# The opening of an eight-core decoder layer: weight halves first, block 4 by halves, positions fetched later

## The chip, the cores and the metric

The program runs on all 8 cores of one Trainium2 chip, and each core computes 128 of the 1024 tokens. The metric is the time on the device, in microseconds, of the slowest core: the median over several runs. Lower is better.

## The reference

One decoder layer on x of 1024 tokens x 1024 channels, all in fp32:

```
x += 1/2 * SwiGLU_1(RMSNorm(x))
h  = RMSNorm(x)
q, k, v, C, B, u, g_attn, g_conv = split(h @ W_in)
a  = SlidingWindowGQA(q, k, v; window 128, sinks, T5 relative bias of positions)
c  = B * conv3_causal(C * u)
x += (sigmoid(g_attn) * a + sigmoid(g_conv) * c) @ W_out
x += CrossAttn(RMSNorm(x), RMSNorm(mem))
x += 1/2 * SwiGLU_2(RMSNorm(x))
out = RMSNorm(x)
```

The first SwiGLU opens the program: `(silu(h @ W_gate) * (h @ W_up)) @ W_down`, with 2816 hidden channels.

## The kernel before

Every core holds two tiles of 128 tokens: its own, and the 128 before them (the halo), which the attention window and the convolution need. All weights come from HBM as a stream of blocks of 128 x 1024 fp32 (512 KB), in the order in which they are used; `stream()` lists the steps. A product in fp32 is made of three products of fp32r operands: every factor is split into a high half (rounded) and a low half (the rest), and high x high, high x low and low x high are summed in PSUM (`three`, L485 to L487). For each block ScalarE therefore makes the high half (`ACT.Copy` into `wsp[..., 0, :]`, L873) and VectorE the low half (a subtraction into `wsp[..., 1, :]`, L1149). TensorE follows with the products.

The five engines run lists written out by hand, and wait on semaphores for each other: `high_made` counts blocks whose high half is made, `low_made` those with a low half, `block_done` those whose products are done. `raw` has 8 places for blocks as they arrive, `wsp` 6 for split ones. SP asks for a block as soon as its place in `raw` is free.

The first SwiGLU goes by chunks of 256 hidden channels. Chunk 0 is blocks 0 to 3, chunk 1 is blocks 4 to 7; each block has two halves (kt even and odd) of 128 input channels, and each half is multiplied with both token tiles. Then TensorE transposes the activations of chunk 0 (`turn_act`, L554), for which ScalarE's SiLU (L937) and VectorE's `act` (L1308) must be done; these need the root mean square of x.

In the opening SP asks for eight pieces `begin` first (kt 0 to 7: 256 columns of transposed x and half a weight block each, 384 KB; L386), then blocks 4 to 7 (L377), then x itself (`xs`, 1 MB, L391), then blocks 8 to 11. ScalarE asks for the small constants `held` (gains and tables, L906). For each kt ScalarE makes the high half of x times the gain (`high`, L882), then that of the weights (L914); VectorE the low half of x (`low`, L1161), then that of the weights (L1200). `half_high` and `half_low` count the even kt, `high_made` and `low_made` the odd ones, with which a block is whole. TensorE waits for both low halves, then makes the three products for either token tile. Before this it runs 15 warm-up products (L643).

GpSimd (POOL) asks for the positions `ipos` (128 x 387 integers) when `high_made` is 2 (L414), then prepares the bias table. VectorE, when block 5's low half is made, waits for the positions in `split_positions` (L1218 and L1221), with blocks 6 and 7 between its steps; then `square_halo` (L1226) squares the halo's x, ScalarE takes the root (L922), VectorE the reciprocal (L1168).

The wait in VectorE's list, unchanged by the diff:

```
def split_positions():
    e.wait_ge(pos_in, 16)
    step(...)            # ihigh, ilow
    keep(SPLIT + 1)      # low half of block 6
    step(...)            # fhigh, flow
    keep(SPLIT + 2)      # low half of block 7
```

Of the kernel before, what the change touches and what calls it, by code (L numbers as in the profile page):

```python
# [16 lines left out]
HALF = 512  # L17
DT, MT = D // P, M // P
# [19 lines left out]
TAB_PARTS = 3  # L38

RAW, SPLIT = 8, 6  # L40
WARM_UP = 15


def stream():
# [94 lines left out]
def hs(h):  # L139
    return slice(h * HALF, (h + 1) * HALF)  # L140
# [6 lines left out]
def build(nc, x, mem, memT, weights, consts, places, final_gain, out):  # L147
    with ExitStack() as ctx:
# [3 lines left out]
        def sem(name):  # L152
            return ctx.enter_context(nc.semaphore(name))
# [63 lines left out]

        raw_in = [sem(f"raw_in{n}") for n in range(RAW)]
        first_in = [sem(f"first_in{kt}") for kt in range(DT)]
        half_high, half_low = sem("half_high"), sem("half_low")  # L220
        ahead_in = [sem(f"ahead_in{n}") for n in range(len(AHEAD_PAIRS))]
        high_made = sem("high_made")
# [70 lines left out]
        def early(kt):  # L293
            return first[:, kt, 0:2 * P]
# [4 lines left out]
        def laid(n, count):  # L299

            at = DT * P * SLICE + (n - HALVED) * P * BLOCK
            return weights[at:at + count * P * BLOCK].rearrange("(a p n) -> p a n", a=count, p=P)

        def lows(n):
            return low_made, SPLIT_NO[n] + 1
# [61 lines left out]
        @block.sync  # L367
        def _(sp):
            def fetch(k):

                if k >= RAW:
                    n = RING[k - RAW]
                    if n in WHOLE:
                        sp.wait_ge(block_done, n + 1)
                    else:
                        sp.wait_ge(*lows(n))
                sp.dma_start(raw[:, k % RAW:k % RAW + 1, :], laid(RING[k], 1)).then_inc(raw_in[k % RAW], 16)  # L377

            def fetch_ahead(k):
                sp.wait_ge(block_done, END[("mk", 5)])  # L380
                n = 2 * AHEAD_PAIRS[k]
                sp.dma_start(ahead[:, 2 * k:2 * k + 2, :], laid(n, 2)
                             ).then_inc(ahead_in[k], 16)

            for kt in range(DT):
                sp.dma_start(first[:, kt, :], weights[kt * P * SLICE:(kt + 1) * P * SLICE].rearrange("(p n) -> p n", p=P)  # L386
                             ).then_inc(first_in[kt], 16)
            for k, n in enumerate(RING):
                fetch(k)
                if n == RAW - 1:  # L390
                    sp.dma_start(xs[:, :, :], x).then_inc(x_in, 16)  # L391
                if n in AHEAD_AT:
                    fetch_ahead(AHEAD_AT.index(n))
            sp.wait_ge(scaled_out[0], 1)
            sp.dma_start(out[:, hs(0)], result[:, hs(0)]).then_inc(out_done, 16)
            sp.wait_ge(out_done, 32)

        @block.gpsimd
        def _(pool):
# [10 lines left out]
            pool.affine_select(out=ident[:, :], in_=ident[:, :], compare_op=ALU.not_equal, fill=1.0,  # L410
                               base=0, pattern=[[-1, P]], channel_multiplier=1).then_inc(made_consts, 1)

            pool.wait_ge(high_made, 2)
            pool.dma_start(ipos[:, :], places).then_inc(pos_in, 16)  # L414
            pool.wait_ge(const_in, 16)
            rest = (tab, tab_rest[:, 0, :], tab_rest[:, 1, :])
# [65 lines left out]
        def _(pe):  # L482
# [9 lines left out]
            def both(src, kt, cols):  # L492
                return [src[:, part, kt, cols] for part in range(2)]

            def rows(step, blocks, outs, tokens, source, norm=None, in_the_middle=None):

                for b in blocks:
                    n = block_at(step, b)
                    if n >= HALVED:
                        pe.wait_ge(*lows(n))  # L500
                    for k in range(2):
                        kt = 2 * b + k
                        if n < HALVED:
                            pe.wait_ge(*((half_low, n + 1), lows(n))[k])
                        if norm is not None:
                            pe.wait_ge(h_low, channel(norm, kt))
                        for o, cols in zip(outs, tokens):
                            ins = three(o, both(source, kt, cols), parts(n, k * HALF, (k + 1) * HALF),
                                        kt == 0, kt == DT - 1)
                        if k == 0 and in_the_middle:  # L510
                            in_the_middle()
                    ins.then_inc(block_done, 1)
# [348 lines left out]
        def _(e):  # L861
# [44 lines left out]
            e.dma_start(held[:, :], consts).then_inc(const_in, 16)  # L906
            e.wait_ge(made_consts, 2)
            e.activation(junk[:, 0:1], ones[:, 0:1], ACT.Copy)
            e.wait_ge(const_in, 16)
            for kt in range(2 * HALVED):  # L910
                n, k = divmod(kt, 2)
                e.wait_ge(first_in[kt], 16)
                high(0, kt, early(kt))
                e.activation(wsp[:, n, 0, hs(k)], early_half(n, k), ACT.Copy).then_inc((half_high, high_made)[k], 1)  # L914
            emitted = HALVED
            keep(RAW)
            e.wait_ge(x_in, 16)
            e.activation(junk[:, :], xs[:, 1, :], ACT.Square, accum_out=ss[:, 1:2]).then_inc(squared, 1)
# [220 lines left out]
        def _(e):  # L1139
# [55 lines left out]
            e.memset(epst[:, :], EPS).then_inc(eps_made, 1)  # L1195
            for kt in range(2 * HALVED):
                n, k = divmod(kt, 2)
                low(0, kt, early(kt))
                e.wait_ge((half_high, high_made)[k], n + 1)
                e.tensor_tensor(wsp[:, n, 1, hs(k)], early_half(n, k), wsp[:, n, 0, hs(k)].bitcast(F32), ALU.subtract  # L1200
                                ).then_inc((half_low, low_made)[k], 1)
            emitted = HALVED
            keep(SPLIT)

            steps = 0
# [409 lines left out]
```

## Time and profile before

| | us |
|---|---|
| median of 3 runs (lowest to highest) | 500.58 (500.31 to 500.87) |
| span of the profiled execution, slowest core (6) | 498.1 |
| spans of the eight cores | 495.3 to 498.1 |
| TensorE busy on core 6 | 484.8 (97%) |
| VectorE busy | 350.5 (70%) |
| ScalarE busy | 314.8 (63%) |

The profile is of one execution; the page gives its span from the first to the last instruction, 498.1 us, and no whole time of its own, and the runs' times lie 2.2 to 2.8 us above that span. Times within the profile count from the span's start. A row of the timeline has start, duration, engine, line, operation, output<-input and, in brackets, how long the engine was idle before and what ended that. PE is TensorE, DVE is VectorE, ACT is ScalarE; L485 is line 485 of the kernel before.

### The profile page before, as it was taken

To read this page: it belongs to the slowest core of one execution; us is meant where nothing else is said; L and a number is where in the kernel's file an instruction comes from. 1 tells how busy PE (TensorE), PEld (TensorE's weight loads), DVE (VectorE), ACT (ScalarE), POOL (GpSimd) and SP (SyncE) were. 2 spreads that over 40 slices of the span, in tenths; PEclk is the share of its full clock that TensorE was granted. 3 is DMA by queue.
4 is the path that set the end of the run, shared out by engine and by line. 5 is a ranking of instruction groups with operands and counts; after the bars stand their busy time and mean duration, and the time that the engine had idled before them with its cause. 6 is when DMAs were issued, how large, how long until landed. Compare 5 with 4: busy or idle time off the path is not lost.

```text
span 498.1 us, 8487 instructions; the slowest of 8 cores (495.3 to 498.1 us)
## 1 busy us (share of the span) xinstructions
PE 484.8 (97%) x2680; PEld 409.9 (82%) x2680; DVE 350.5 (70%) x447; ACT 314.8 (63%) x452; POOL 41.3 (8%) x75
## 2 busy tenths in 40 slices
PE   7999999999999999999999999999999999999994
PEld 6778888888888888988999888988888868888883
DVE  3679764765977567664335978986933979998893
ACT  4676344437545434584257898768764899888773
POOL 0203210110110000011121001200001000000001
PEclk9999999999999999999999999999999999999999
DMA  7996998645645755539486998999899999988951
GB/s 218 326 339 197 268 334 288 197 141 215 230 131 192 250 155 217 178 113 309 168 249 207 299 321 284 276 345 346 237 332 340 335 309 335 321 287 236 320 206 42
DMA packets 34874, 125.67 MB, mean 252 GB/s; under 512 B 4176, under 2 KB 4304, under 8 KB 34448
## 3 DMA queue, kind: packets, MB, share of 16 engines
q1 hardware_dynamic: 31632, 114.57, 69.1%
q0 software_dynamic: 2912, 10.23, 7.7%
q8 instruction: 23, 0.38, 0.3%
q10 hardware_dynamic: 288, 0.34, 0.2%
q14 instruction: 19, 0.16, 0.1%
HBM read 124.53 MB, written 0.59 MB: 251 GB/s over the span
## 4 chain that ended last, share of the span: by engine, by line
PE 92%; DMA 3%; ACT 1%; issue 1%; DVE 1%; SPq 1%; ACTq 0%; DVEq 0%
PE bank L485 26%; PE bank L487 26%; PE bank L486 25%; PE bank L526 6%; DMA raw<-in_weights 3%; PE bank L554 2%; PE bank L716 1%; PE bank L592 1%; SPq L386 1%; PE bank L702 1%; PE bank L610 1%; PE bank L691 1%; PE bank L821 1%; PE bank L802 1%; ACT wsp L873 1%
## 5 line engine op out<-in xcount | busy, mean ns | idle before, releaser
L873 ACT ACTIVATE wsp<-raw 128x1024 fp32r<-128x1024 f32 x188 | 196.3, 1059 | 94.5 <-PE bank L487 78.1
L1149 DVE TENSOR_TENSOR wsp<-raw,wsp 128x1024 fp32r<-128x1024 f32 x188 | 222.0, 1225 | 15.8 <-ACT wsp L873 14.7
L485 PE MATMUL bank<-wsp,hT 128*128 128x512 f32 x376 | 149.1, 397 | 4.1 <-DVE wsp L1200 2.2
L487 PE MATMUL bank<-wsp,hT 128*128 128x512 f32 x376 | 146.7, 390 | 0.0
L486 PE MATMUL bank<-wsp,hT 128*128 128x512 f32 x376 | 146.4, 389 | 0.0
L485 PEld LDWEIGHTS bank<-wsp,hT 128*128 128x128 f32 x376 | 70.6, 188 | 20.3 <-issue 6.6
L487 PEld LDWEIGHTS bank<-wsp,hT 128*128 128x128 f32 x376 | 70.6, 188 | 15.1
L486 PEld LDWEIGHTS bank<-wsp,hT 128*128 128x128 f32 x376 | 70.7, 188 | 13.8
L485 PE MATMUL bank<-wsp,actT 128*128 128x512 f32 x132 | 53.4, 404 | 0.0
L487 PE MATMUL bank<-wsp,actT 128*128 128x512 f32 x132 | 51.6, 391 | 0.0
L486 PE MATMUL bank<-wsp,actT 128*128 128x512 f32 x132 | 51.4, 390 | 0.0
L1308 DVE SCALAR_TENSOR_TENSOR act<-bank,rstd,sil 128x256 f32<-128x256 f32 x33 | 14.9, 479 | 26.8 <-ACT sil L937 26.0
L526 PE MATMUL bank<-hF,raw 128*128 128x130 f32 x256 | 30.0, 275 | 0.0
L526 PEld LDWEIGHTS bank<-hF,raw 128*128 128x128 f32 x256 | 29.2, 190 | 0.1
L487 PEld LDWEIGHTS bank<-wsp,actT 128*128 128x128 f32 x132 | 24.8, 188 | 5.5
L486 PEld LDWEIGHTS bank<-wsp,actT 128*128 128x128 f32 x132 | 24.9, 188 | 4.7
L485 PEld LDWEIGHTS bank<-wsp,actT 128*128 128x128 f32 x132 | 24.8, 188 | 4.5
L937 ACT ACTIVATE sil<-bank,rstd 128x256 f32<-128x256 f32 x33 | 14.4, 471 | 15.4 <-PE bank L487 15.3
L1262 DVE SCALAR_TENSOR_TENSOR hot<-rep,held,inrange 128x1024 bf16<-128x1024 bf16 x8 | 10.3, 1283 | 18.6 <-PE bank L592 18.5
L403 POOL DMA_DIRECT2D rep<-rel_dram x32 | 15.8, 500 | 81.5 <-DVE hot L1262 78.0
L485 PE MATMUL bank<-memhT,wsp 128*128 128x256 f32 x64 | 18.5, 289 | 0.0
L486 PE MATMUL bank<-memhT,wsp 128*128 128x256 f32 x64 | 18.1, 283 | 0.0
(187 smaller groups left out, 516.7 us busy)
## 6 DMA issues: line engine op xcount, KB each, us to landing
raw<-in_weights SPq DMA_DIRECT2D x204, 512.0 KB, 8.0
begin<-in_weights SPq DMA_DIRECT2D x8, 384.0 KB, 8.9
ahead<-in_weights SPq DMA_DIRECT2D x3, 1024.0 KB, 12.1
rep<-rel_dram POOLq DMA_DIRECT2D x32, 64.0 KB, 5.6
xs<-in_x SPq DMA_DIRECT2D x1, 1024.0 KB, 20.1
begin<-in_mem POOLq DMA_DIRECT2D x1, 1024.0 KB, 11.6
begin<-in_memT POOLq DMA_DIRECT2D x1, 1024.0 KB, 16.3
ahead_bias<-in_weights POOLq DMA_DIRECT2D x1, 1024.0 KB, 13.1
```

The costliest lines, as they stand in the source:

```text
L386: sp.dma_start(first[:, kt, :], weights[kt * P * SLICE:(kt + 1) * P * SLICE].rearrange("(p n) -> p n", p=P)).then_inc(first_in[kt], 16)
L403: pool.dma_start(rep[32 * g:32 * g + 32, r % 2, :], bass.AP(rel_dram, (g * KEYS // 4 + r * KPR) * P, [[0, 32], [1, KPR * P]])).then_inc(re ...
L485: pe.matmul(o, lhs[0], rhs[0], start=start, stop=False)
L486: pe.matmul(o, lhs[0], rhs[1], start=False, stop=False)
L487: return pe.matmul(o, lhs[1], rhs[0], start=False, stop=stop)
L526: ins = pe.matmul(o[:, 0:CONV_TOK], come(block)[:, kt * P:(kt + 1) * P], hF[:, kt, :], start=kt == 0, stop=kt == DT - 1)
L554: ins = pe.transpose(turn_bank(f)[:, k * W + i * P:k * W + (i + 1) * P], act[:, c % 2, i, k * P:(k + 1) * P], ident[:, :])
L873: e.activation(wsp[:, slot(n), 0, :], come(n), ACT.Copy).then_inc(high_made, 1)
L937: e.activation(sil[:, c % 2, i, :], gu_bank(f, c, i)[:, 0:FC], ACT.Silu, scale=rstd[:, 3 if f else 0, t:t + 1]).then_inc(silu_done, 1)
L1149: e.tensor_tensor(wsp[:, slot(n), 1, :], come(n), wsp[:, slot(n), 0, :].bitcast(F32), ALU.subtract).then_inc(low_made, 1)
L1262: e.scalar_tensor_tensor(out=hot[:, :, :].rearrange("p k q -> p (k q)"), in0=rep[:, r % 2, :], scalar=lim[:, 1:2], in1=inrange[:, :], op0= ...
L1308: e.scalar_tensor_tensor(out=act[:, c % 2, i, :], in0=gu_bank(f, c, i)[:, FC:], scalar=rstd[:, 3 if f else 0, t:t + 1], in1=sil[:, c % 2, ...
```

## The change

All edits lie in the opening:

- 12 warm-up products instead of 15.
- ScalarE makes a kt's high weight half ahead of x's high half, and waits for `held` only behind the first weight half; VectorE likewise makes the low weight half ahead of x's low half.
- TensorE, for blocks 0 to 4 (`halves`), makes high x high for both token tiles when the two high halves are there, then high x low weights, then low x high, with a wait ahead of each pair.
- Block 4 is fetched, split and multiplied by halves of 512 columns (`HALVED_TOO`): two DMAs, two copies, two subtractions.
- `ipos` is asked for when `high_made` is 5 instead of 2.

```
-WARM_UP = 15
+WARM_UP = 12
+HALVED_TOO = 4
...
-                sp.dma_start(raw[:, k % RAW:k % RAW + 1, :], laid(RING[k], 1)).then_inc(raw_in[k % RAW], 16)
+                if RING[k] == HALVED_TOO:
+                    sp.dma_start(raw[:, k:k + 1, hs(0)], laid(RING[k], 1)[:, :, hs(0)]).then_inc(first_half_in, 16)
+                    sp.dma_start(raw[:, k:k + 1, hs(1)], laid(RING[k], 1)[:, :, hs(1)]).then_inc(raw_in[k], 16)
+                else:
+                    sp.dma_start(raw[:, k % RAW:k % RAW + 1, :], laid(RING[k], 1)).then_inc(raw_in[k % RAW], 16)
...
-            pool.wait_ge(high_made, 2)
+            pool.wait_ge(high_made, HALVED_TOO + 1)
             pool.dma_start(ipos[:, :], places).then_inc(pos_in, 16)
...
+            def halves(n, b, outs, tokens, source):
+                for k in range(2):
+                    kt = 2 * b + k
+                    high, low = parts(n, k * HALF, (k + 1) * HALF)
+                    pe.wait_ge(*((half_high, n + 1), (high_made, n + 1))[k])
+                    if n < HALVED:
+                        pe.wait_ge(h_high, channel(0, kt))
+                    for o, cols in zip(outs, tokens):
+                        pe.matmul(o, source[:, 0, kt, cols], high, start=kt == 0, stop=False)
+                    pe.wait_ge(*((half_low, n + 1), (low_made, n + 1))[k])
+                    for o, cols in zip(outs, tokens):
+                        pe.matmul(o, source[:, 0, kt, cols], low, start=False, stop=False)
+                    if n < HALVED:
+                        pe.wait_ge(h_low, channel(0, kt))
+                    for o, cols in zip(outs, tokens):
+                        ins = pe.matmul(o, source[:, 1, kt, cols], high, start=False, stop=kt == DT - 1)
+                return ins
...
-            e.wait_ge(const_in, 16)
             for kt in range(2 * HALVED):
                 n, k = divmod(kt, 2)
                 e.wait_ge(first_in[kt], 16)
+                e.activation(wsp[:, n, 0, hs(k)], early_half(n, k), ACT.Copy).then_inc((half_high, high_made)[k], 1)
+                if kt == 0:
+                    e.wait_ge(const_in, 16)
                 high(0, kt, early(kt))
-                e.activation(wsp[:, n, 0, hs(k)], early_half(n, k), ACT.Copy).then_inc((half_high, high_made)[k], 1)
-            emitted = HALVED
+            n = HALVED_TOO
+            for k in range(2):
+                e.wait_ge(*((first_half_in, 16), come_in(n))[k])
+                e.activation(wsp[:, n, 0, hs(k)], come(n)[:, hs(k)], ACT.Copy).then_inc((half_high, high_made)[k], 1)
+            emitted = HALVED_TOO + 1
             keep(RAW)
```

VectorE's list has the same edit with its subtraction. Only the order in the opening moves. On ScalarE, from its first copy of a weight half to the last of the opening, before (L882 is x's high half, L914 the weights', L873 a whole block):

```order
L882 ACTIVATE hT<-begin,held 128x256 [waits first_in7]
L914 ACTIVATE wsp<-begin 128x512
L873 ACTIVATE wsp<-raw 128x1024 [waits raw_in0]
L873 ACTIVATE wsp<-raw 128x1024 [waits raw_in1]
L873 ACTIVATE wsp<-raw 128x1024 [waits raw_in2,block_done]
L873 ACTIVATE wsp<-raw 128x1024 [waits raw_in3,block_done]
L918 ACTIVATE junk,ss<-xs 128x1024 [waits x_in]
```

and now, from kt 7 on (L908 is x's high half, L938 and L945 the weights', L899 a whole block):

```order
L938 ACTIVATE wsp<-begin 128x512 [waits first_in7]
L908 ACTIVATE hT<-begin,held 128x256
L945 ACTIVATE wsp<-raw 128x512 [waits first_half_in]
L945 ACTIVATE wsp<-raw 128x512 [waits raw_in0]
L899 ACTIVATE wsp<-raw 128x1024 [waits raw_in1]
L899 ACTIVATE wsp<-raw 128x1024 [waits raw_in2,block_done]
L899 ACTIVATE wsp<-raw 128x1024 [waits raw_in3,block_done]
L949 ACTIVATE junk,ss<-xs 128x1024 [waits x_in]
```

The two copies of block 4 stand where one stood; with the second of them `high_made` becomes 5. On VectorE, from kt 7 to the reciprocal, before:

```order
L1161 SCALAR_TENSOR_TENSOR hT<-begin,held,hT 128x256 [waits h_high]
L1200 TENSOR_TENSOR wsp<-begin,wsp 128x512 [waits high_made]
L1149 TENSOR_TENSOR wsp<-raw,wsp 128x1024 [waits high_made] x2
L1218 TENSOR_SCALAR ihigh<-ipos 128x387 [waits pos_in]
L1219 TENSOR_SCALAR ilow<-ipos 128x387
L1149 TENSOR_TENSOR wsp<-raw,wsp 128x1024 [waits pos_step,high_made]
L1221 CAST fhigh<-ihigh 128x387
L1221 CAST flow<-ilow 128x387
L1149 TENSOR_TENSOR wsp<-raw,wsp 128x1024 [waits pos_step,high_made]
L1226 SCALAR_TENSOR_TENSOR sil,ss<-xs 128x1024 [waits x_in]
L1168 RECIPROCAL rstd<-rstd 128x2 [waits rooted]
```

and now:

```order
L1230 TENSOR_TENSOR wsp<-begin,wsp 128x512 [waits high_made]
L1192 SCALAR_TENSOR_TENSOR hT<-begin,held,hT 128x256 [waits h_high]
L1236 TENSOR_TENSOR wsp<-raw,wsp 128x512 [waits half_high]
L1236 TENSOR_TENSOR wsp<-raw,wsp 128x512 [waits high_made]
L1180 TENSOR_TENSOR wsp<-raw,wsp 128x1024 [waits high_made]
L1254 TENSOR_SCALAR ihigh<-ipos 128x387 [waits pos_in]
L1255 TENSOR_SCALAR ilow<-ipos 128x387
L1180 TENSOR_TENSOR wsp<-raw,wsp 128x1024 [waits pos_step,high_made]
L1257 CAST fhigh<-ihigh 128x387
L1257 CAST flow<-ilow 128x387
L1180 TENSOR_TENSOR wsp<-raw,wsp 128x1024 [waits pos_step,high_made]
L1262 SCALAR_TENSOR_TENSOR sil,ss<-xs 128x1024 [waits x_in]
```

Block 4's subtraction is now two; `ihigh`, which waits for the positions, stands between block 5 and block 6 as before. On TensorE the first half block, before:

```order
L643 MATMUL bank<-ones 128x128 x14
L485 MATMUL bank<-wsp,hT 128x512 [waits half_low,h_low]
L486 MATMUL bank<-wsp,hT 128x512
L487 MATMUL bank<-wsp,hT 128x512
L485 MATMUL bank<-wsp,hT 128x512
```

and now:

```order
L669 MATMUL bank<-ones 128x128 x11
L510 MATMUL bank<-wsp,hT 128x512 [waits half_high,h_high]
L510 MATMUL bank<-wsp,hT 128x512
L513 MATMUL bank<-wsp,hT 128x512 [waits half_low]
L513 MATMUL bank<-wsp,hT 128x512
L517 MATMUL bank<-wsp,hT 128x512 [waits h_low]
L517 MATMUL bank<-wsp,hT 128x512
```

The number of products is the same; only their order and waits differ.

## Rows read from the trace of the kernel before

**Rows 1.** Cores: span, mean granted TensorE clock.
```profile
core 2: 495.3 us, clock 0.999
...
core 6: 498.1 us, clock 0.999
```
**Rows 2.** Windows, core 6: busy time (instructions) of each engine in a stretch, clock, DMA.
```profile
100.00:200.00 100.00, 100.00 (x567) 82.53 (x567) 68.69 (x87) 49.00 (x58) 5.89 (x12) 1.00 0.58 192
```
**Rows 3.** Timeline of TensorE: first product and L554 of core 6, L554 of core 2.
```profile
8.41 0.47 PE L485 MATMUL bank<-wsp,hT 128*128 128x512 f32 x1 [1.58 <-DVE wsp L1200]
...
33.74 0.63 PE L554 MATMUL bank<-ident,act 128*128 128x128 f32 x4 [1.08 <-DVE act L1308]
...
31.29 0.63 PE L554 MATMUL bank<-ident,act 128*128 128x128 f32 x4 [0.25 <-DVE act L1308]
```
**Rows 4.** Chain of waits, core 6, opening: start, us, what.
```profile
21.72 1.07 ACT wsp L873
...
24.25 0.47 PE bank L485
24.73 0.23 PE bank L486
...
32.72 0.31 DVE act L1308
```
**Rows 5.** Timeline of VectorE, core 6.
```profile
24.03 0.35 DVE L1218 TENSOR_SCALAR ihigh<-ipos 128x387 int32<-128x387 int32 x1
...
24.82 1.23 DVE L1149 TENSOR_TENSOR wsp<-raw,wsp 128x1024 fp32r<-128x1024 f32 x1 [0.17 <-DVE ilow L1219]
...
26.76 1.23 DVE L1149 TENSOR_TENSOR wsp<-raw,wsp 128x1024 fp32r<-128x1024 f32 x1 [0.17 <-DVE flow L1221]
28.19 1.23 DVE L1226 SCALAR_TENSOR_TENSOR sil<-xs 128x1024 f32<-128x1024 f32 x1 [0.20 <-DMA xs<-in_x]
```
**Rows 6.** DMA, core 6, 0 to 60 us: busy tenths; issues, KB, us to landing.
```profile
DMA  0299999999999999999999999897930187999999
...
xs<-in_x SPq DMA_DIRECT2D x1, 1024.0 KB, 20.1
...
rel_dram<-near POOLq DMA_DIRECT2D x1, 64.0 KB, 3.6
```
**Rows 7.** Timeline of ScalarE, core 6.
```profile
6.33 0.51 ACT L882 ACTIVATE hT<-begin,held 128x256 fp32r<-128x256 f32 x1 [3.27 <-DMA held<-in_consts]
...
11.63 0.61 ACT L914 ACTIVATE wsp<-begin 128x512 fp32r<-128x512 f32 x1
...
18.24 1.06 ACT L873 ACTIVATE wsp<-raw 128x1024 fp32r<-128x1024 f32 x1 [0.46 <-DMA raw<-in_weights]
```
**Rows 8.** Timelines, core 6: GpSimd's issue of the positions, SP's of x.
```profile
12.90 0.71 POOL L414 DMA_DIRECT2D ipos<-in_places  x1 [11.00 <-ACT wsp L914]
...
7.98 0.71 SPq L391 DMA_DIRECT2D xs<-in_x  x1
```
**Rows 9.** Landing: positions on cores 6 and 7; final gain on core 6.
```profile
DMA to landing us min/median/max: 8.6/8.6/8.6
...
DMA to landing us min/median/max: 7.2/7.2/7.2
...
DMA to landing us min/median/max: 9.1/9.1/9.1
```
**Rows 10.** The page's list of DMA issues, core 6.
```profile
ahead_bias<-in_weights POOLq DMA_DIRECT2D x1, 1024.0 KB, 13.1
```
**Rows 11.** Windows, core 6 (columns as in rows 2).
```profile
1.50:4.00 2.50, 2.45 (x11) 2.48 (x12) 0.00 (x0) 1.49 (x2) 0.29 (x1) 1.00 0.57 157
...
5.00:6.00 1.00, 1.00 (x11) 1.00 (x10) 0.00 (x0) 0.00 (x0) 0.00 (x0) 1.00 0.91 180
...
491.70:494.00 2.30, 0.05 (x1) 0.00 (x0) 1.48 (x4) 1.38 (x5) 0.91 (x1) 1.00 0.00 0
...
496.60:498.10 1.50, 0.00 (x0) 0.00 (x0) 0.00 (x0) 0.00 (x0) 0.00 (x0) 0.51 0.33 124
```

More of the change, by code:

```diff
@@ L219, in build @@
         first_in = [sem(f"first_in{kt}") for kt in range(DT)]
+        first_half_in = sem("first_half_in")
         half_high, half_low = sem("half_high"), sem("half_low")
@@ L498, in rows @@
                     n = block_at(step, b)
-                    if n >= HALVED:
-                        pe.wait_ge(*lows(n))
+                    if n <= HALVED_TOO:
+                        ins = halves(n, b, outs, tokens, source)
+                        ins.then_inc(block_done, 1)
+                        continue
+                    pe.wait_ge(*lows(n))
                     for k in range(2):
                         kt = 2 * b + k
-                        if n < HALVED:
-                            pe.wait_ge(*((half_low, n + 1), lows(n))[k])
                         if norm is not None:
@@ L1197, in _ @@
                 n, k = divmod(kt, 2)
-                low(0, kt, early(kt))
                 e.wait_ge((half_high, high_made)[k], n + 1)
@@ L1201, in _ @@
                                 ).then_inc((half_low, low_made)[k], 1)
-            emitted = HALVED
+                low(0, kt, early(kt))
+            n = HALVED_TOO
+            for k in range(2):
+                e.wait_ge((half_high, high_made)[k], n + 1)
+                e.tensor_tensor(wsp[:, n, 1, hs(k)], come(n)[:, hs(k)], wsp[:, n, 0, hs(k)].bitcast(F32), ALU.subtract
+                                ).then_inc((half_low, low_made)[k], 1)
+            emitted = HALVED_TOO + 1
             keep(SPLIT)
```

## The prediction

> **What bounds the kernel now.** I read the cores first [rows 1]: all run at a granted clock of 0.999, and core 6 is the slowest, with 498.1 us. The median of the three runs is 500.58 us, 2.5 us more than this span; I work on the span and carry the difference over. For the middle, one line is enough [rows 2]: TensorE is busy for 100 of 100 us. What the change can move is therefore the moment from which TensorE runs without a stop, and that lies in the opening. The timeline shows it [rows 3]: at 33.74 us TensorE, idle for 1.08 us, begins the transposes of chunk 0's activations (L554). Call this moment T. From T to the end are 464.4 us on core 6 (498.1 - 33.7); on core 2, whose T is 31.29 us, 464.0 us (495.3 - 31.3). What delays T by a microsecond delays the end by one.
>
> What sets T? The chain of waits [rows 4] goes through block 5: ScalarE's copy, once its DMA is there, at 21.72, TensorE at 24.25; and it comes to `act` at 32.72. That last step I don't follow. `act` waits only for a count of four blocks, done long before, and for SiLU; the chain takes the last event of a shared semaphore. VectorE's own rows [rows 5] give another cause. x, asked for at 7.98 [rows 8], takes 20.1 us [rows 6] and is there at 28.1. At 28.19 VectorE squares the halo tokens; root, reciprocal, ScalarE's table load for SiLU, SiLU and `act` follow, each waiting for the one before: 33.74 - 28.19 = 5.55 us from the square to T. So block 5 could come earlier today and T would stay.
>
> **Part one: products earlier.** Copying the weight half ahead of x's, and beginning with high by high, lets TensorE begin when two copies are done instead of four operations. Before, the first product stands at 8.41 [rows 3]. Afterwards it needs x's high half, which still waits for the gains (`held`) and so still begins at 6.33 and takes 0.51 us [rows 7]: some 6.9 us, 1.5 us earlier. The 12 warm-up products end before that. Their three missing ones cost nothing as long as TensorE has slack before T, and it has. Block 4 by halves adds one DMA on SP, one copy on ScalarE and one subtraction on VectorE, all before block 5 is there; TensorE can begin on its first half before its second has landed. All of this makes blocks 0 to 4 end earlier. None of it makes x land earlier, so I count 0 for T.
>
> **Part two: positions later.** The DMA of `ipos` (193.5 KB, POOL) moves from `high_made` 2 to 5, that is, from behind kt 3's weight copy to behind the copy of block 4's second half. Nothing else is queued behind it on POOL but five small operations on `tab`, first wanted by the bias rounds. But VectorE waits for it (`pos_in`) in a place that the change leaves alone: behind block 5's low half and ahead of block 6's. Today this is free: issued at 12.90 [rows 8], landed 8.6 us later [rows 9] at 21.5, wanted at 24.03 [rows 5], 2.5 us to spare.
>
> When would it land now?
> - Block 4's copy begins at 18.24 today, just after a wait for its DMA [rows 7]. The second half cannot come before that, but for what `ipos` itself delayed it (its packets came about then; I allow 0.5 us). A half copy takes 0.61 us: done at 18.85.
> - From the end of kt 3's copy (11.63 + 0.61 = 12.24) to the issue at 12.90 are 0.66 us. The new issue: 19.5 us.
> - From issue to landing: 7.2 us on core 7 and 8.6 us on core 6 [rows 9], the extremes of the eight. These are for the same bytes with full queues. Bounds outside: 3.6 us for `rel_dram`, issued on POOL at 40.6, when the engines of the DMA have little to do (in the row of tenths, 1.5 us each, the 28th to 32nd; from the 3rd on it was 9s) [rows 6], and 13.1 us for a transfer of 1,024 KB [rows 10]. `gfin`, 512 KB from the same queue in a full stretch, took 9.1 us [rows 9]. From 23 us on it shares the engines with x, whose rows are 8 KB against 4 KB of a block. I take 9.0 us, nearest to core 6's own and to `gfin`: landed at 28.5.
>
> **What the wait costs.** From `ihigh` to the halo's square VectorE needs 3.96 us (24.03 to the end of block 7's low half, 26.76 + 1.23) [rows 5]; x is there by then. With the 5.55 us after it T becomes landing + 9.5 us = 38.0, against 33.74: +4.3 us. Is VectorE really last? TensorE wants block 6's low half, which is ready 2.0 us after the landing (26.05 - 24.03), at 30.5. Blocks 6 and 7 are 2 blocks x 2 halves x 2 token tiles x 3 products = 24 products, one every 0.23 us [rows 4], 5.5 us: done at 36.0, before 38.0. So VectorE is last, and TensorE idles twice: ahead of block 6 (its 12 products for block 5, which begin at 24.25 today, take 2.7 us and end by 27 at the latest, earlier if block 5 lands earlier: 3.5 us or more) and 2 us ahead of T.
>
> The sum: parts one, block 4 and warm-up 0; the positions' wait +4.3 us. The span goes from 498.1 to 502.4, the time from 500.58 to 504.8 us (+0.85%).
>
> One rule of the Trainium skill speaks for an earlier landing. Its page "DMA: Bandwidth & Descriptors" (section "Anatomy of one DMA — SWDGE (gpsimd) path") puts a transfer of this queue at about 2.0 us plus bytes over 436 GB/s; an estimate by that page is 2.5 us here, which would land the positions at 22.0 and make the whole wait vanish, for 500.6 us. The trace doesn't agree where the queues are full: 7.2 to 8.6 us [rows 9].
>
> **The rivals.**
> - *The positions land in time* (no change). By 24.2 us T is what x makes it, 33.74, and the time 500.6 us. That needs at most 4.7 us from issue to landing. For it: 3.6 us with quiet queues [rows 6]. Against it: SP has all of blocks 5 to 11 and x outstanding at that time, and no core was below 7.2. The page just named stands for this one. Chance 0.06.
> - *The chain of waits is right* (faster). If block 5's landing sets T after all, and the positions, no longer beside it, give it back what separated it from block 4 (copies at 18.24 and 21.72, 3.5 us for 512 KB, about twice its share), T drops by the excess, some 1.5 us: 499.1 us. It decides this way only if the positions also land by about 22.5 us. Chance 0.05.
> - *The clock falls as well* (slower still). TensorE's idle stretch before block 6, 3.5 us or more, is longer than any other inside the run. At the end of core 6's run the last product stands at 491.7 us, and the granted clock, still 1.00 up to 494.0, is at 0.51 from 496.6 on, which is 1.2 GHz instead of 2.4 [rows 11]. At the start warm-up products pass at 11 in 2.5 us and soon after at 11 in 1.0 us [rows 11]: the low level, and the high one (the clock's column reads 1.00 in both, but the pace tells them apart). Were all 24 products at the low level, at twice 0.23 us each, they would take 11.0 us and TensorE would be last: 30.5 + 11.0 = 41.5, +7.8 us. Were the clock back after some 3.5 us of work, as at the start, the loss of 1.8 us would vanish in the 2 us of slack. Between these, or with positions that land after 11 us rather than 9: 507 to 508.5 us. Chance 0.12. The Trainium skill's page "TensorE: Matmul & The Clock Gate" (section "What's actually happening") has the idle engine throttled and activity releasing it, which is the direction of this rival.
> - *The change doesn't do what it says.* The order of instructions shows the copies, products and halves where the diff puts them; I give this nothing.
>
> **How the numbers follow.** The forecast, slower by the positions' wait, has 0.77: with 7.2 us to the landing and block 4 half a microsecond earlier, T is 35.7, +2.0 us, 502.5; with 11 us, +6.3 us, 506.9. The likeliest value is 504.8 us. A range of 502.3 to 507.5 us takes in the forecast and the lower part of the clock rival, and leaves out the two in which the landing is early. A difference under 0.2% (1 us) can't be told from none here. Faster by more than that: 0.05; within it: 0.06; slower: 0.89.
>
> **What would show it.** In the profile of the changed kernel, right: `ipos` issued near 19.5 us and landing some 9 us later; VectorE idle for 4 to 6 us before `ihigh`, put down to the DMA of `ipos`; TensorE's first product near 6.9, an idle stretch of 3.5 us or more before block 6, then about 2 us before T near 38, and 464 us from T to the end. Wrong: `ihigh` directly behind block 5's low half with T at 33 or earlier (rival one or two); granted clock of 0.5 in a stretch around 30 us and TensorE, not `act`, last before T (rival three); a middle in which TensorE idles would mean that the shift isn't passed on.

## The result and the profile after

The changed kernel takes 505.12 us (median of 6 runs, 504.4 to 507.29) where the kernel before, beside it on the same chip, takes 500.73 us (6 runs, 500.12 to 502.24): a ratio of 1.0087, with a 95% interval of 1.0064 to 1.011. The profiled execution took 505.3 us. In some executions of the experiments below the cores of one die ran at a lower granted clock and took some per cent longer; every ratio and mean leaves these out, which leaves two executions of the kernel with a later x and four to eleven of each of the others there. As before, T is the moment at which TensorE begins the transposes of chunk 0's activations, L580 in the changed kernel.

The cores first, against [rows 1]: all are slower, and the mean granted clock is 0.990 to 0.995. Before it was 0.996 to 0.999 (0.999 on the two cores of [rows 1], but not on all eight).

```profile
core 4: 499.5 us, clock 0.995
...
core 6: 503.8 us, clock 0.991
```

In the middle nothing has changed. In the windows view of core 6 (columns as in [rows 2]) TensorE is still busy for 100 of 100 us; around 30 us, where it was at full clock, it now isn't:

```profile
28.00:30.00 2.00, 0.00 (x0) 0.00 (x0) 0.39 (x2) 0.65 (x2) 0.00 (x0) 1.00 0.95 343
...
32.00:34.00 2.00, 2.00 (x5) 1.57 (x6) 1.83 (x3) 0.00 (x0) 0.00 (x0) 0.50 1.04 291
...
38.00:40.00 2.00, 2.00 (x11) 1.56 (x10) 1.82 (x6) 2.00 (x3) 0.00 (x0) 1.00 0.75 178
100.00:200.00 100.00, 100.00 (x579) 82.60 (x579) 67.59 (x87) 49.03 (x60) 5.88 (x12) 1.00 0.62 202
```

Read the counts beside the clock: at 0.50 five or six products pass in 2 us, at 1.00 eleven. The timeline of GpSimd on core 6 shows the issue of the positions, against [rows 8]:

```profile
20.83 0.71 POOL L420 DMA_DIRECT2D ipos<-in_places  x1 [18.92 <-ACT wsp L945]
```

and the view of the tile `ipos` its landing, against [rows 9]:

```profile
DMA to landing us min/median/max: 8.7/8.7/8.7
```

VectorE's timeline on core 6 (columns as in [rows 5]) shows who pays. `ihigh`, which stood directly behind block 5's low half, now has 6.23 us of idle time in front of it; the halo's square behind it, which waited for x before, waits for nothing but its turn:

```profile
21.99 1.38 DVE L1180 TENSOR_TENSOR wsp<-raw,wsp 128x1024 fp32r<-128x1024 f32 x1 [1.02 <-ACT wsp L899]
29.61 0.36 DVE L1254 TENSOR_SCALAR ihigh<-ipos 128x387 int32<-128x387 int32 x1 [6.23 <-DMA ipos<-in_places]
...
33.49 1.22 DVE L1262 SCALAR_TENSOR_TENSOR sil<-xs 128x1024 f32<-128x1024 f32 x1
...
38.01 0.88 DVE L1344 SCALAR_TENSOR_TENSOR act<-bank,rstd,sil 128x256 f32<-128x256 f32 x2 [0.57 <-ACT sil L968]
```

TensorE's timeline on core 6, against [rows 3]: an earlier first product, 5.28 us of idle time ahead of block 6, products that begin 0.43 us apart instead of 0.23, and L580 (T) with no idle time before it.

```profile
7.31 0.70 PE L510 MATMUL bank<-wsp,hT 128*128 128x512 f32 x2 [0.43 <-ACT hT L908]
...
31.78 0.76 PE L491 MATMUL bank<-wsp,hT 128*128 128x512 f32 x1 [5.28 <-DVE wsp L1180]
32.34 0.63 PE L492 MATMUL bank<-wsp,hT 128*128 128x512 f32 x1
32.77 0.63 PE L493 MATMUL bank<-wsp,hT 128*128 128x512 f32 x1
...
39.95 0.60 PE L580 MATMUL bank<-ident,act 128*128 128x128 f32 x4
```

The chain of waits of core 6, against [rows 4], now tells this story itself: block 4's copies, the issue, the landing, block 6's low half, TensorE.

```profile
18.89 0.61 ACT wsp L945
19.54 0.64 ACT wsp L945
...
20.83 8.68 DMA ipos<-in_places
30.41 1.24 DVE wsp L1180
31.78 0.76 PE bank L491
```

The same reading on all eight cores, from their timelines and their granted clock (us; "low clock" is the stretch around 30 us in which it was 0.50):

| core | `ipos` issued | to landing | `ihigh` | `act` ends | T | low clock | T to the end |
|---|---|---|---|---|---|---|---|
| 0 | 18.51 | 7.7 | 26.34 | 35.62 | 36.76 | 27.44 to 34.26 | 463.6 |
| 1 | 19.88 | 8.5 | 28.43 | 37.72 | 37.86 | 30.75 to 34.17 | 463.7 |
| 2 | 20.59 | 8.0 | 28.65 | 37.93 | 38.87 | 29.27 to 36.10 | 463.6 |
| 3 | 20.21 | 7.8 | 28.09 | 37.37 | 37.78 | 27.65 to 34.48 | 463.6 |
| 4 | 18.60 | 7.5 | 26.20 | 35.48 | 35.62 | 29.76 to 33.17 | 463.8 |
| 5 | 19.80 | 8.5 | 28.39 | 37.68 | 37.83 | 30.41 to 33.82 | 463.8 |
| 6 | 20.83 | 8.7 | 29.61 | 38.88 | 39.95 | 30.49 to 37.32 | 463.8 |
| 7 | 18.91 | 7.3 | 26.35 | 35.63 | 36.74 | 27.35 to 34.17 | 463.8 |

Two things stand in it. `ihigh` to the end of `act` is 9.27 to 9.29 us on every core: what the landing costs VectorE is passed on whole. And T follows `act` by 0.14 or 0.15 us on cores 1, 4 and 5, but by 0.4 to 1.1 us on the other five, those with the longer low clock: there TensorE was last. In the mean of the eight cores this adds 0.5 us to the 0.14 of a hand-over.

### The profile page after: what moved, and what is told of

It is laid out like the page before. It is cut to its first block, busy times and chain, and to the rows that moved or that the text cites. A ratio compares the mean times of both kernels' runs of the same rounds, so it can differ in the third digit from the quotient of the medians.

```text
span 503.8 us, 8499 instructions; the slowest of 8 cores (499.5 to 503.8 us)
## 1 busy us (share of the span) xinstructions
PE 487.6 (97%) x2674; PEld 411.8 (82%) x2674; DVE 350.1 (70%) x448; ACT 314.3 (62%) x453; POOL 41.1 (8%) x75
## 4 chain that ended last, share of the span: by engine, by line
PE 91%; DMA 4%; ACT 2%; DVE 1%; issue 1%; SPq 1%; ACTq 0%; DVEq 0%; POOLq 0%
PE bank L491 26%; PE bank L493 25%; PE bank L492 25%; PE bank L552 6%; DMA raw<-in_weights 3%; DMA ipos<-in_places 2%; PE bank L580 1%; PE bank L742 1%; PE bank L618 1%; SPq L392 1%; PE bank L728 1%; PE bank L636 1%; PE bank L717 1%; PE bank L847 1%; PE bank L828 1%
## 5 line engine op out<-in xcount | busy, mean ns | idle before, releaser
L899 ACT ACTIVATE wsp<-raw 128x1024 fp32r<-128x1024 f32 x187 | 195.2, 1059 | 93.8 <-PE bank L493 82.1
L491 PE MATMUL bank<-wsp,hT 128*128 128x512 f32 x356 | 142.2, 399 | 6.8 <-DVE wsp L1180 6.8
L493 PE MATMUL bank<-wsp,hT 128*128 128x512 f32 x356 | 139.9, 393 | 0.0
L492 PE MATMUL bank<-wsp,hT 128*128 128x512 f32 x356 | 139.6, 392 | 0.0
L491 PEld LDWEIGHTS bank<-wsp,hT 128*128 128x128 f32 x356 | 67.6, 190 | 21.8 <-issue 8.4
L493 PEld LDWEIGHTS bank<-wsp,hT 128*128 128x128 f32 x356 | 67.4, 189 | 14.5
L492 PEld LDWEIGHTS bank<-wsp,hT 128*128 128x128 f32 x356 | 67.7, 190 | 13.3
L1298 DVE SCALAR_TENSOR_TENSOR hot<-rep,held,inrange 128x1024 bf16<-128x1024 bf16 x8 | 10.3, 1284 | 18.6 <-PE bank L618 18.5
L491 PE MATMUL bank<-memhT,wsp 128*128 128x256 f32 x64 | 18.5, 289 | 0.0
## 6 DMA issues: line engine op xcount, KB each, us to landing
xs<-in_x SPq DMA_DIRECT2D x1, 1024.0 KB, 18.5
```

The source lines that it names most:

```text
L491: pe.matmul(o, lhs[0], rhs[0], start=start, stop=False)
L492: pe.matmul(o, lhs[0], rhs[1], start=False, stop=False)
L493: return pe.matmul(o, lhs[1], rhs[0], start=False, stop=stop)
L899: e.activation(wsp[:, slot(n), 0, :], come(n), ACT.Copy).then_inc(high_made, 1)
L1298: e.scalar_tensor_tensor(out=hot[:, :, :].rearrange("p k q -> p (k q)"), in0=rep[:, r % 2, :], scalar=lim[:, 1:2], in1=inrange[:, :], op0= ...
```

## The experiments

**Theory**: the positions' late landing holds VectorE, in order, and with it the whole chain to T; the rest of the change is worth nothing at T. **Rivals**: something else in the change costs the time (products by halves, block 4, warm-up); the lower clock makes up a good part of the cost; the late transfer hurts the stream of blocks wherever its wait stands.

Ratios are against the kernel before on the same chip. The slowest core of eight scatters with the landings, so the last column has a steadier measure: the mean of the eight cores' spans, over the runs that the ratio uses, minus that of the kernel before.

| run | ratio (95%) | mean span, us |
|---|---|---|
| changed kernel, again | 1.0075 (1.0057 to 1.0094) | +4.25 |
| positions early in the changed kernel | 0.9985 (0.9972 to 0.9998) | -0.42 |
| the same, again | 0.9986 (0.9969 to 1.0002) | -0.39 |
| positions late in the kernel before | 1.0104 (1.009 to 1.0118) | +4.43 |
| idle stretch filled | 1.0076 (1.0062 to 1.009) | +3.78 |
| the same, again | 1.0075 (1.0054 to 1.0095) | +3.83 |
| positions at `high_made` 4 | 1.004 (1.0028 to 1.0052) | +2.39 |
| wait moved behind `act` | 1.0015 (0.9998 to 1.0033) | +1.06 |
| wait just ahead of `act` | 1.0022 (1.0004 to 1.0039) | +1.30 |
| positions early, x later | 1.0061 (1.0031 to 1.009) | +2.16 |
| positions early, 15 warm-up products | 1.0009 (0.9987 to 1.0031) | +0.06 |

### Only the positions: taken out, and alone

In the changed kernel:

```
-            pool.wait_ge(high_made, HALVED_TOO + 1)
+            pool.wait_ge(high_made, 2)
```

> The changed kernel with one edit undone: the positions are asked for when high_made is 2, as before; order, halves of block 4 and 12 warm-up products stay. Theory (the late positions are the whole loss, and T, where TensorE begins the transposes of chunk 0, is set by x's landing and the 5.5 us of work behind it): back to the time before, 500.2 to 501.0 us, no idle time of VectorE ahead of ihigh, first product near 7, TensorE idle ahead of T for more than before (2 us or more) because its products end earlier while x doesn't land earlier. Rival one (block 5 or the early products set T, as the chain of waits has it): 0.5 to 1.5 us faster than before, 499.1 to 500.1, and no idle time ahead of T. Rival two (some of the loss lies in the halves, the waits per pair of products or the warm-up): 502 us or more.

And the kernel before with that line alone the other way (`HALVED + 1` is 5):

```
-            pool.wait_ge(high_made, 2)
+            pool.wait_ge(high_made, HALVED + 1)
```

> The kernel before with one edit alone: the positions are asked for when high_made is 5, that is, behind block 4's whole copy. Theory: all of the loss, 504.5 to 506.0 us; positions issued near 19.5 to 20.5 and landing 7.2 to 9 us later, VectorE idle for 3 to 6 us ahead of ihigh, the clock at half for 3 to 7 us near 30 us. Rival (the positions cost little by themselves, the loss comes from several edits together): 501 to 503 us.

The first: `ihigh` without idle time, T from 31.5 to 32.9 us, and TensorE waits for `act` ahead of T on every core; its row on core 2, the slowest:

```profile
32.86 0.63 PE L580 MATMUL bank<-ident,act 128*128 128x128 f32 x4 [1.19 <-DVE act L1344]
```

The whole loss is gone, and a little more; TensorE's idle time ahead of T is 0.75 to 1.2 us, less than the 2 us that were expected. The second has all of it, with nothing else of the change: on core 6 VectorE waits as in the changed kernel.

```profile
28.28 0.36 DVE L1218 TENSOR_SCALAR ihigh<-ipos 128x387 int32<-128x387 int32 x1 [6.16 <-DMA ipos<-in_places]
```

So one line makes the loss, and products by halves, block 4 and warm-up take no part in it that can be told from the scatter.

### How late is too late

```
-            pool.wait_ge(high_made, HALVED_TOO + 1)
+            pool.wait_ge(high_made, HALVED)
```

> The changed kernel with the positions asked for when high_made is 4 instead of 5 (before: 2). Theory (cost is the landing that comes too late, microsecond for microsecond): issued at 17.0 to 18.2 us, landed some 8 us later near 25.5, VectorE idle for 2 to 3.5 us ahead of ihigh, T 34 to 35.5, no fall of the clock or one that costs nothing, time 1.5 to 3 us above the kernel before. Rival one (there is slack for it): T at 33 or less, time as before. Rival two (most of the cost is not the wait): time as the changed kernel's, 4 us above before.

It ran beside the changed kernel itself, for which was expected:

> The changed kernel once more, beside the next run on one chip. Both theories: 1.006 to 1.011 times the kernel before; issue of the positions 18.5 to 20.8 us, T 35.6 to 40. Theory (the wait for the positions sets T, and the clock that falls in TensorE's idle stretch adds some 1 us on cores where TensorE is then last): on most cores the granted clock is 0.50 for some us from about 30 us on, TensorE does not idle ahead of T, and the time is 0.5 to 2 us above that of the kernel with the idle stretch filled. Rival (the clock's fall is hidden by VectorE's chain, as the prediction had it): the two are within 0.5 us.

Issued at 17.5 to 18.9 us, landed 7.9 to 8.4 us later. On core 4, the slowest (GpSimd's and VectorE's timelines):

```profile
18.90 0.72 POOL L420 DMA_DIRECT2D ipos<-in_places  x1 [17.00 <-ACT wsp L938]
...
26.91 0.36 DVE L1254 TENSOR_SCALAR ihigh<-ipos 128x387 int32<-128x387 int32 x1 [3.57 <-DMA ipos<-in_places]
```

Beside the changed kernel the mean issue is 2.0 us earlier (18.21 instead of 20.25), the mean T 1.75 us (35.80 instead of 37.55), and the mean span 1.9 us (2.39 instead of 4.25 above the kernel before). Nearly microsecond for microsecond, as the theory has it; T itself was up to 0.9 us later than expected, because kt 7's copy, and so the issue, was later. The clock fell on six cores near 30 us here as well, and T is 0.14 to 0.15 us behind `act` on all eight: where the fall ends early enough, it costs T nothing. Not all of this run's time is T's: on cores 2, 4 and 6 T to the end is 464.8 to 465.6 us, against 463.8 to 463.9 on the other five, because TensorE idles 0.9 to 1.9 us more for VectorE some 365 to 373 us behind T. That is why core 4 is the slowest; what starts it was not looked into.

### What the lower clock costs

In the changed kernel, between the products of block 5 and those of block 6, into a bank that nothing else uses then:

```
+                    if (f, d, b) == (0, 1, 2):
+                        for _ in range(16):
+                            pe.matmul(bank[7][:, 0:P], ones[:, :], ones[:, :], start=True, stop=True)
```

> The changed kernel with 16 warm-up products (ones times ones into the unused bank 7) between the products of block 5 and those of block 6, where TensorE idled for 3.4 to 5.3 us. Nothing is taken away; they should keep the clock up. Theory (the fall of the clock makes TensorE last before T on the cores where it stays low for 6.8 us, by up to 1.1 us on core 6): no low clock near 30 us, T = end of act + 0.14 us on every core, the slowest core 0.3 to 1.1 us faster than the changed kernel, 504.0 to 504.8 us. Rival one (VectorE is last in any case): 505.1 us with the clock up. Rival two (the fall has another cause than the idle stretch): clock at half near 30 us as before, 505.1 us.

And again, beside the changed kernel on one chip:

> The changed kernel with 16 warm-up products between blocks 5 and 6, on the same chip as the changed kernel itself. Theory: T is the end of act plus 0.14 us on every core, TensorE idle about 1.5 us ahead of T, no low clock near 30 us, time 0.5 to 2 us under the changed kernel's and still 3 us or more above the kernel before. Rival (clock hidden): within 0.5 us of the changed kernel.

In both no core has a low clock near 30 us, and TensorE is back to waiting for `act`, on all eight cores by 1.2 to 1.6 us. On core 3 of the second, TensorE's row at T:

```profile
38.93 0.63 PE L584 MATMUL bank<-ident,act 128*128 128x128 f32 x4 [1.56 <-DVE act L1348]
```

Core 3 of the changed kernel in the run beside it has the largest cost of the clock there: 4.03 us of idle time ahead of block 6, `act` done at 36.62, and T 1.3 us behind it:

```profile
29.52 0.77 PE L491 MATMUL bank<-wsp,hT 128*128 128x512 f32 x1 [4.03 <-DVE wsp L1180]
...
37.93 0.60 PE L580 MATMUL bank<-ident,act 128*128 128x128 f32 x4
```

In the time the expected 0.5 to 2 us didn't come: 1.0075 with the stretch filled, 1.0075 without. The mean span is 0.4 us shorter with it (3.83 against 4.25), but the means of single executions scatter by up to 0.7 us among themselves. The traces say the same of the size: beyond the hand-over T follows `act` by 0.5 us in the mean of the cores in the table above and by 0.2 us in the second run of the changed kernel. The clock falls on every core, but TensorE has 1.2 to 1.6 us to spare ahead of T at full speed, and that hides most of it. The slowest core is mostly the one with the latest landing, with the clock's part or without it.

### The wait elsewhere: is the late transfer itself harmful?

All of `split_positions` moved behind `act` of chunk 0 (with the low halves of blocks 9 and 10 between its steps in place of those of 6 and 7), the DMA still at `high_made` 5:

```
-            split_positions()
+            keep(SPLIT + 2)
             square_halo()
...
                     if f == 0 and c == 0:
+                        split_positions()
                         distances()
```

> The changed kernel with VectorE's steps on the positions moved behind act of chunk 0 (block 9's and 10's low halves between them), so that blocks 6, 7, 8 and x's square no longer stand behind the wait; the positions are asked for as late as in the changed kernel. Theory (the cost is VectorE's place in its queue, not the transfer): the whole loss goes, T is set by x again, 499.8 to 501.0 us; VectorE's idle time ahead of ihigh is under 1 us. Rival one (the transfer beside x delays x as much as it did blocks 5 and 6 before, and that is the loss): 502 us or more. Rival two (products that begin earlier and block 5 without a neighbour now bring T forward): 499.0 to 499.8 us.

T is 31.4 to 33.2 us, as without the wait, so the late transfer as such costs T nothing that shows. But T to the end is 465.0 to 465.3 us, 1.2 us more than with the positions early (463.7 to 464.1). On every core TensorE then waits twice for a low half, 0.75 us together, as VectorE makes these four operations first; the rest of the 1.2 us isn't accounted for. The longer of the two on core 6 (its timeline):

```profile
46.26 0.47 PE L491 MATMUL bank<-wsp,actT 128*128 128x512 f32 x1 [0.51 <-DVE wsp L1180]
```

With `ihigh` and `ilow` just ahead of `act` and only the casts behind it:

> The changed kernel with the positions still asked for late, but the wait and the two operations on them (ihigh, ilow) moved to VectorE's idle moment just ahead of act, the casts behind act. Theory (only the place of the wait costs; VectorE is full behind T, so that what is moved there comes back as time): the positions are there, no idle ahead of ihigh, T 31.5 to 33.5 us, T to the end 464.3 to 464.8 us (465.0 to 465.3 with all of it behind act, 463.7 to 464.1 with the positions early), time within 0.7 us of the kernel before. Rival (the late transfer itself takes from the stream of blocks): T to the end 465 us or more, time 1 us above the kernel before.

`ihigh` doesn't wait (its idle time is 0), so the transfer is early enough even there. But what I took for an idle moment of VectorE was none: on core 3 `act`, which waited for SiLU, now waits for `ilow`.

```profile
32.21 0.35 DVE L1254 TENSOR_SCALAR ihigh<-ipos 128x387 int32<-128x387 int32 x1
...
33.02 0.88 DVE L1349 SCALAR_TENSOR_TENSOR act<-bank,rstd,sil 128x256 f32<-128x256 f32 x2 [0.18 <-DVE ilow L1255]
```

T is 32.4 to 34.0 us. T to the end is 464.6 to 464.9 us on cores 0, 4 and 6, nearly as expected, and 465.2 to 467.5 us on the other five, where the clock fell to 0.50 about T or behind it; on three of these five (1, 3 and 7) 0.6 to 1.8 us of it are again idle time of TensorE, some 365 to 378 us behind T. The time is 1.1 us above the kernel before, not within the 0.7 us that were expected. So of the +4.25 us, 2.95 to 3.2 us hang on where the wait stands; behind T the late transfer as such can't be told from the price of VectorE's four operations in a place where it is full.

### Does x set T, and do three warm-up products matter?

The changed kernel with positions early, once more:

> The changed kernel with the positions asked for early (high_made 2) once more, beside the next two runs on one chip. T 31.5 to 33 us, TensorE idle for 0.7 to 1.3 us ahead of it on every core, T to the end 463.7 to 464.1 us; 0.997 to 1.000 times the kernel before.

and with x asked for one block later:

```
-                if n == RAW - 1:
+                if n == RAW:
                     sp.dma_start(xs[:, :, :], x).then_inc(x_in, 16)
```

> As the run before, but x is asked for behind block 8 instead of block 7: 512 KB more ahead of it. Theory (with the positions early, T is x's landing, the halo's square and the 5.4 us behind it; the reordered products have slack): VectorE idle for 2 to 3.5 us ahead of the halo's square, put down to the DMA of xs, T later by 2.5 to 3.5 us on every core, time 2.5 to 3.5 us above that of the run before. Rival (the chain of waits is right: a block sets T): T and time as in the run before.

VectorE now idles for x and T follows the halo's square by 5.55 us, as in the kernel before; on core 1 (its VectorE, then its TensorE):

```profile
28.68 1.23 DVE L1262 SCALAR_TENSOR_TENSOR sil<-xs 128x1024 f32<-128x1024 f32 x1 [1.34 <-DMA xs<-in_x]
...
34.23 0.63 PE L580 MATMUL bank<-ident,act 128*128 128x128 f32 x4 [2.57 <-DVE act L1344]
```

Mean T is 33.81 us instead of 32.06, later by 0.3 us on core 4 and by 0.9 to 3.3 us on the other seven; the expected 2.5 to 3.5 us is nearly double the mean of 1.75. The rest of the time comes from elsewhere, and it was not expected: T to the end is 463.9 us on cores 4 and 7, and 465.4 to 466.5 us on the other six. On those six the clock fell just about T or behind it. The windows of core 1 and then of core 4, which had 2.41 us of idle time ahead of T and kept its clock:

```profile
34.00:36.00 2.00, 1.77 (x8) 1.56 (x9) 1.83 (x5) 2.00 (x3) 0.00 (x0) 0.73 0.89 307
36.00:38.00 2.00, 2.00 (x6) 1.51 (x6) 1.83 (x5) 2.00 (x5) 0.00 (x0) 0.50 0.82 274
...
34.00:36.00 2.00, 2.00 (x10) 1.65 (x9) 1.83 (x5) 2.00 (x4) 0.00 (x0) 1.00 1.07 332
36.00:38.00 2.00, 2.00 (x10) 1.69 (x9) 1.78 (x4) 2.00 (x4) 0.00 (x0) 1.00 0.92 317
```

Six products in 2 us against ten. Behind T nothing hides this: 1.5 to 2.6 us (465.4 to 466.5 minus 463.9). The same fall ahead of T, in the changed kernel, cost 0.4 us in the mean.

Does x alone set T when the positions are early? In the kernel before, the halo's square waits for x on cores 3, 6 and 7 (0.20 to 0.53 us). On the other five x landed 0.1 to 0.45 us ahead of the square, and it stands directly behind block 7's low half, at the end of a row of work with no idle time over 0.2 us in it, which began on VectorE when block 5's or block 6's copy was there. On core 0 of the kernel before VectorE's row shows no idle time:

```profile
27.00 1.22 DVE L1226 SCALAR_TENSOR_TENSOR sil<-xs 128x1024 f32<-128x1024 f32 x1
```

In the two runs of the changed kernel with positions early it is so on seven and on three of the eight cores. So x and these blocks, which come to the square through VectorE's list, arrive within 0.7 us of each other, and either can be last. With the steps on the positions out of that list (moved behind `act`) the square waits for x on every core, and T came no earlier.

With the positions early and 15 warm-up products instead of 12:

> As the first of this call (positions early), with 15 warm-up products instead of 12. Theory (TensorE has 0.7 to 1.3 us of slack ahead of T, so three products at the start cost and give nothing): T and time as without them, within 0.5 us. Rival (the three products less are what makes the changed code with early positions 0.15% faster than the kernel before): time as the kernel before, 0.7 us above the first of this call.

The intervals of this run and of the one beside it overlap, T is 31.3 to 33.1 us and T to the end 463.7 to 464.3 us. This doesn't decide whether three products cost nothing or some tenths.

### Where the 0.15% come from

> The kernel before itself, for its trace on the same chip: T 31.3 to 33.8 us, TensorE idle 0.2 to 1.6 us ahead of it, T to the end 464.0 to 464.8 us. If the 0.15% lie behind T, T to the end is 0.3 us or more longer than in the first run of this call on most cores; if they lie in the opening, the T of the slowest core is later.

T is 30.9 to 33.0 us (mean 32.21; with the reordered opening 32.06): the reordering moves T by nothing that can be told from the scatter. T to the end is 464.0 to 464.6 us, in the mean 0.4 us longer than the 463.7 to 463.9 us of the changed kernel with positions early, which is all of the -0.39 us in mean span. Most of it lies at one place, 315 us behind T, that the change doesn't touch: TensorE's wait for a low half there is 0.49 or 0.50 us on every core of the kernel before and 0.21 or 0.22 us on every core of the other. TensorE's rows of core 1, of the kernel before:

```profile
347.96 0.47 PE L485 MATMUL bank<-wsp,hT 128*128 128x512 f32 x1 [0.50 <-DVE wsp L1149]
```

and of the changed kernel with positions early:

```profile
345.79 0.47 PE L491 MATMUL bank<-wsp,hT 128*128 128x512 f32 x1 [0.21 <-DVE wsp L1180]
```

ScalarE's timelines show what differs ahead of them: the load of the table for the square root, once with and once without idle time.

```profile
344.53 1.28 ACT L892 ACT_TABLE_LOAD   x1 [0.41 <-ACT junk L889]
```

```profile
342.36 1.28 ACT L918 ACT_TABLE_LOAD   x1
```

Why it starts at once in one program and not in the other, the trace doesn't say; it stays open. So the fastest version here is the changed one with positions early, ahead of the kernel before by 0.15% at most (the interval of its second run reaches 1.0002), and its gain is not that of a faster opening.

## Why the prediction was right, and where it was not

- **The bound**: right. T to the end is 463.6 to 463.8 us on the eight cores against 464.0 to 464.8 before, so what moves T moves the end.
- **Part one counts 0 for T**: right. With the positions early, mean T is 32.06 us against 32.21 in the kernel before on that chip. The first product was to come near 6.9 and came at 6.3 to 8.1 us; that x's landing and 5.55 us can set T is what the run with a later x shows. That x alone sets it, so that "block 5 could come earlier today and T would stay", was read on core 6 and is not so on every core, as shown there.
- **The issue at 19.5 us**: 18.5 to 20.8 us, on core 6 20.83. From the copy to the issue it is 0.65 us, as reckoned (0.66); the second copy of block 4 ended 1.3 us later on this core than I allowed for, because its DMA did.
- **9.0 us to the landing**: 7.3 to 8.7 us, on core 6 8.68. The row of the same transfer in a full stretch was the right price; the 13.1 us [rows 10] was no near bound. The estimate of 2.5 us by the Trainium skill's page "DMA: Bandwidth & Descriptors" (section "Anatomy of one DMA — SWDGE (gpsimd) path") was off by a factor of three with queues this full: no core of any run landed the positions in under 6.9 us.
- **9.5 us from the landing to T**: 29.51 to 39.02 (the end of `act` and 0.14 us), 9.5 us.
- **"So VectorE is last", TensorE done 2 us earlier**: this step failed. It took full clock for granted ahead of T, against the rival that I priced apart. The idle stretch came (5.28 us; 3.5 or more was forecast), the clock fell on all eight cores, and TensorE was not idle ahead of T on any of them; on five it was last, by 0.3 to 1.0 us beyond the 0.14 of a hand-over. The rival's mechanism is real and its forecast of 507 us is not: its own aside, that a clock that comes back early vanishes in the slack, is what cores 1, 4 and 5 show, and filling the stretch saved 0.4 us of mean span. The sign that the prediction named for this rival, a clock of 0.5 near 30 us with TensorE last, is what the five cores show. The Trainium skill's "TensorE: Matmul & The Clock Gate" (section "What's actually happening") has idleness lower the clock, and the trace agrees in direction; but core 4 of the kernel before with late positions idled for 3.54 us at the same place and kept its clock at 1.00.
- **The sum**: on core 6 T was forecast at 38.0 and came at 39.95 (+1.0 from the landing, which is 1.3 from the issue less 0.3 in the transfer, and +0.9 from the clock), T to the end came 0.6 us shorter; the span 503.8 instead of 502.4. That the time is nevertheless within 0.5 us of 504.8 has luck in it. I carried 2.5 us from span to time, the median of some runs over the span of another. Of one and the same execution they differ by less: 1.5 us here (505.3 and 503.8), 1.8 us in the kernel before (498.86 and 497.1).
- **The rivals on the other side**: neither came. The positions did not land in time. And the blocks' products don't set T: with positions early they are done 0.6 to 1.5 us ahead of it (in the kernel before they were last on core 7, by 0.2 us). Where a block does bear on T, it is through VectorE's list.

## What to carry to other kernels

When the issue of a DMA is moved later, look up where its consumer stands in its engine's own list: what follows the wait there is late by as much, needed or not, and asking 2.0 us earlier gave 1.75 us back. Price a transfer by a row of the same queue in the same kind of stretch. And when a wait opens an idle stretch on TensorE, ask on which side of the next join its slower products fall: ahead of one at which another engine would otherwise be last, they cost some 0.4 us in the mean here and at most 1.2 us on one core; behind it, 1.5 to 2.6 us.

## What the runs showed of the hardware that was not expected

- The granted clock's fall isn't settled by the length of one idle stretch alone. It fell behind 1.89 us of idle time (core 5 with the wait just ahead of `act`) and did not behind 2.41 us (core 4 with x later) or 3.54 us (core 4 of the kernel before with the positions late).
- The low stretch in the changed kernel was 3.4 us long on three cores and 6.8 us on five (the table above).
- The positions (193.5 KB from GpSimd's queue) took 6.9 to 8.8 us to land when issued between 11 and 14 us, and 7.0 to 9.2 us when issued between 17 and 21 us: moving them changed when they land, and hardly how long they take.
- A table load on ScalarE came 0.41 us behind the instruction before it in one program and directly behind it in another, far from any edit; TensorE's wait behind it is 0.50 and 0.21 us, about 0.3 us of the end.
